# Projection stage of a hybrid attention kernel: first two tokens normalised one by one, batch steps put between products, loads and the latents' norm reordered

## Chip, cores and metric

One Trainium2 chip, eight NeuronCores, each running the same program on its own share of the queries and heads. The metric is the device time of one execution in microseconds, that of the slowest core.

## The reference, cut to what matters

```python
def rmsnorm(x, g):
    y = x * rsqrt(mean(x * x, axis=-1) + 1e-6)
    return y * g

def hybrid_layer(x, g_norm, w_in, kv_norm_g, ...):      # x: 16 meta tokens + 2048 frames, 1024 wide
    h = rmsnorm(x, g_norm)
    proj = h @ w_in                                      # columns of 14 parts
    (q_a, ckv, q_i, k_i, w_i, g_a, q_b, k_b, v_b, g_b, q_c, k_c, v_c, g_c) = split(proj)
    ckv = rmsnorm(ckv, kv_norm_g)                        # the 128-wide latents, 64 index keys beside them
    ...                                                  # sparse attention over latents, window attention,
    ...                                                  # stick-breaking attention, gates, output projection
```

A last RMS norm follows. The change concerns the first part alone: the norm of the tokens, their projection and the norm of the latents.

## The kernel before, in words

`project_tokens` (L148) does the projection. The tokens are taken in 20 tiles of 128, in ten batches of two: tiles 0 to 2 are the core's own tokens, tile 3 the 16 meta tokens, 4 to 19 the context. Each token tile goes through: its load on SyncE's queue into one of four places of `xt` (512 KB); the sum of squares on ScalarE (`squares`, L576, one per token, then one root for the batch, L579); mean, reciprocal and a Newton step on VectorE (`inverse_root`, L697 to L701) and the scaling by the inverse root and the gain row (L714, one per token; script step "stats" holds all of this); eight transposes on TensorE into two PSUM banks (step "tr", L470); a high part copied by ScalarE (L586) and a low part, the difference, by VectorE (L720; step "h"). Every product is made of three passes over such parts, high by high, low by high, high by low, eight slices deep: 24 matmuls.

The weights of the core's own columns come as 32 pieces: 30 tiles of 128x1024, and the two pieces (9 and 10) of the latents' weights. A piece is loaded raw by SyncE (L392) into one of four places, piece n after the low part of piece n-4; step "split" makes its high part on ScalarE (L599) and its low part on VectorE (L741). A "prod" step u is one product of own columns (L507; 256 columns wide, 400 for k_b and v_b, which are units 8 and 9; unit 10 is w_i, and 11 and 12 are transposes, v_rows and w_rows, L481). Its evacuation "evac" is a high part on ScalarE (L622, L618) and for some a low part on VectorE (L730) into one of three stage buffers, which GpSimd then stores (L437 to L446); unit u needs the store of unit u-3 to have landed. Product u waits for the evacuation of u-2, as two PSUM banks take turns. At evacuation 6 GpSimd also issues the load of the indexer's queries (`load_queries`, L102) ahead of its store.

The latents (steps "lat", 24 matmuls on one context or meta tile, L526) are copied out by ScalarE (L632); "lstat" takes their squares (L640), mean (L747), root (L644) and inverse; "lscale" scales them on ScalarE (L650); "latT" transposes them on TensorE (L539, L540), and "cev" takes high (L659, L660) and low parts (L756, L759), which SyncE stores (L141, L144). The first latents share one PSUM bank, so that a product waits for the copy of the one before it; later ones alternate between two.

The order of all this is one list, `script` (L217 to L272), and every engine, SyncE and GpSimd too, goes through it and issues its part of each step in that order. Batches 0 to 4 have own products between their steps (`own_at`; `spread` deals the steps out evenly between them), 5 to 9 have none. Before, batches 0 and 1 have their steps in one block, and those of batch 1 stand behind two of its products, so that product 6 is the first behind them:

```python
        if b < 2:
            before = 2 * b
            add_products(mine[:before])
            script += steps
            add_products(mine[before:])
            continue
```

Behind the projection come the keys and the choice, the stick-breaking attention, the softmax mixers and the output projection, all unchanged.

Of the kernel before, what the change touches and what calls it, by code (L numbers as in the profile page):

```python
# [147 lines left out]
def project_tokens(nc, ps, key_weights, t, h_hi, h_lo, plain, ki, qi, wi, key_raw, eye, scr, c_stored):  # L148
# [68 lines left out]
    script = [("stats", 0)]  # L217
# [18 lines left out]
    need_pieces(2)  # L236
    for b in range(BATCHES + 2):
# [16 lines left out]
        if b >= 3:  # L254
# [19 lines left out]
    with ExitStack() as ctx:  # L274
# [97 lines left out]
        def _(sp):  # L372
            def load_batch(b):
                for tok in range(BATCH * b, BATCH * b + BATCH):
# [188 lines left out]
        def _(act):  # L563
# [5 lines left out]
            def squares(b):  # L569
                for tok in range(BATCH * b, BATCH * b + BATCH):  # L570
# [6 lines left out]
                act.wait_ge(ms_done, b + 1)  # L577
                at = slice(BATCH * b, BATCH * b + BATCH)
# [84 lines left out]
            for what, i in script:  # L663
# [10 lines left out]
                elif what == "lstat":  # L674
                    latent_squares(i)
                elif what == "lscale":
# [5 lines left out]
        def _(dve):  # L682
# [20 lines left out]
            def normalise(b):  # L703
                at = slice(BATCH * b, BATCH * b + BATCH)
                dve.wait_ge(sq_done, BATCH * (b + 1))
                nc.vector.tensor_scalar(ssq[:, at], ssq[:, at], 1.0 / D_MODEL, EPS, ALU.mult, ALU.add).then_inc(ms_done, 1)
                dve.wait_ge(root_done, b + 1)
                inverse_root(ssq[:, at], root[:, at], inv[:, at], tmp[:, 0, :], tmp[:, 1, :]).then_inc(inv_done, 1)
                dve.wait_ge(inv_done, b + 1)
# [1843 lines left out]
```

## Time and profile before

| | us |
|---|---|
| median of 3 runs | 687.64 (685.67 to 690.89) |
| the execution profiled | 687.83 |
| span of its slowest core, core 3 | 686.1 |
| spans of the eight cores | 674.4 to 686.1 |

| engine, core 3 | busy us | share of the span |
|---|---|---|
| TensorE matmul | 622.0 | 91% |
| VectorE | 422.9 | 62% |
| ScalarE | 342.9 | 50% |
| GpSimd | 106.5 | 16% |

The span goes from a core's first instruction to its last; the time of the execution also holds what lies around it. Matmuls overlap, so that a busy TensorE can still be slow: the granted clock (PEclk) is 1.00 at full speed, 0.50 at half. In a row of the timeline the bracket says how long the engine had been idle before the instruction and what ended the wait; "x16" is that many instructions merged.

### The profile page before, as it was taken

Reading aid. Unit: us, or ns where it says so; the run is one execution under the profiler, and the core shown is the slowest. Engines: PE = TensorE matmul, PEld = TensorE weight load, DVE = VectorE, ACT = ScalarE, POOL = GpSimd, SP = SyncE. Lnnn points to the kernel's source line nnn. Section 1 sums busy time; section 2 is a strip of 40 time slices with the busy share of each in tenths; the row PEclk is TensorE's granted clock in tenths of the full one; section 3 lists DMA queues with packets and bytes.
Section 4 is the critical chain, followed back from the end, with each engine's and each line's share of the span. In section 5 each row is a group of like instructions: output and inputs, shape, how many; then the busy total and the mean of one; then the engine's idle time right before and its main releaser. Section 6 shows DMA issues by size and latency. Waiting matters only on the chain. (4 is left out here: it accounts for less than half of the span.)

```text
span 686.1 us, 11612 instructions; the slowest of 8 cores (674.4 to 686.1 us)
## 1 busy us (share of the span) xinstructions
PE 622.0 (91%) x4427; PEld 555.9 (81%) x4427; DVE 422.9 (62%) x710; ACT 342.9 (50%) x658; POOL 106.5 (16%) x95
## 2 busy tenths in 40 slices
PE   2868999997898999999999999899978989999895
PEld 1868999997787899998788888787757979887784
DVE  4662575547745746799999966666764435443344
ACT  4452665646655634144453134575656647556142
POOL 0222131210002110112005222220041510000000
PEclk9999999999999999999999999999999999999899
DMA  8878876633325261223203869799600200000081
GB/s 207 252 233 226 263 204 204 202 102 109 121 78 164 65 166 51 81 99 105 76 1 95 199 159 188 165 259 266 161 1 31 94 32 2 2 1 1 11 298 62
DMA packets 80839, 86.31 MB, mean 126 GB/s; under 512 B 9120, under 2 KB 70112, under 8 KB 79632
## 3 DMA queue, kind: packets, MB, share of 16 engines
q1 hardware_dynamic: 78368, 78.65, 41.2%
q0 software_dynamic: 2416, 6.91, 3.2%
q8 instruction: 36, 0.59, 0.4%
q14 instruction: 19, 0.16, 0.1%
HBM read 61.99 MB, written 18.30 MB: 117 GB/s over the span
## 5 line engine op out<-in xcount | busy, mean ns | idle before, releaser
L134 PE MATMUL first_ps<-h_hi,key_weights 128*128 128x416 f32 (+1 forms) x320 | 86.1, 350 | 2.4 <-PEq L274 1.9
L1077 PE MATMUL first_ps<-key_weights,h_hi 128*128 128x512 f32 (+1 forms) x272 | 85.2, 394 | 0.2 <-DVE m_stage L1305 0.2
L507 PE MATMUL first_ps<-h_hi 128*128 128x256 f32 (+1 forms) x240 | 72.0, 300 | 8.1 <-DVE p_stage L730 5.6
L507 PE MATMUL first_ps<-h_lo,h_hi 128*128 128x256 f32 (+1 forms) x240 | 70.2, 292 | 0.0
L507 PE MATMUL first_ps<-h_hi,h_lo 128*128 128x256 f32 (+1 forms) x240 | 69.7, 291 | 0.0
L134 PEld LDWEIGHTS first_ps<-h_hi,key_weights 128*128 128x128 f32 x320 | 58.7, 188 | 3.1 <-issue 2.9
L1077 PEld LDWEIGHTS first_ps<-key_weights,h_hi 128*128 128x128 f32 (+1 forms) x272 | 49.4, 182 | 13.4 <-issue 0.7
L1258 DVE TENSOR_SCALAR_CACHE_REDUCE plain_ki<-plain_first_keys,m_small 128x2064 f16<-128x2064 f32 x24 | 56.5, 2355 | 0.0
L1685 DVE TENSOR_TENSOR_SCAN m_rem<-m_rem,key_raw 128x1024 f32<-128x1024 f32 x16 | 36.6, 2287 | 31.7 <-ACT m_rem L1638 31.7
L134 PE MATMUL first_ps<-h_lo,key_weights 128*128 128x416 f32 (+1 forms) x160 | 55.9, 349 | 0.0
L507 PEld LDWEIGHTS first_ps<-h_hi 128*128 128x128 f32 x240 | 47.4, 197 | 8.9 <-issue 6.0
L1192 ACT ACTIVATE plain_qi<-m_row,m_small 128x1040 uint8<-128x1040 f32 x24 | 27.9, 1163 | 52.2 <-DVE m_small L1249 43.9
L1077 PE MATMUL first_ps<-key_weights,h_lo 128*128 128x512 f32 (+1 forms) x136 | 53.5, 393 | 0.0
L507 PEld LDWEIGHTS first_ps<-h_hi,h_lo 128*128 128x128 f32 x240 | 47.5, 198 | 0.0
L507 PEld LDWEIGHTS first_ps<-h_lo,h_hi 128*128 128x128 f32 x240 | 47.0, 196 | 0.0
L1995 PE MATMUL mixed_ps<-h_lo,a_qa 128*128 128x344 f32 (+1 forms) x240 | 43.5, 320 | 0.1
L2133 ACT ACTIVATE a_pT<-mixed_ps 128x512 f32<-128x512 f32 (+1 forms) x56 | 31.1, 595 | 24.9 <-PE mixed_ps L2030 17.0
L526 PE MATMUL first_ps<-p_lat_hi,h_hi 128*128 128x192 f32 (+1 forms) x136 | 37.5, 276 | 1.6 <-ACT p_latr L632 1.6
L1187 ACT ACTIVATE first_ps<-first_ps 128x688 f32<-128x688 f32 (+1 forms) x40 | 26.9, 672 | 24.1 <-PE first_ps L1167 23.4
L1995 PEld LDWEIGHTS mixed_ps<-h_lo,a_qa 128*128 128x128 f32 x240 | 34.8, 188 | 4.0 <-issue 1.9
L1125 POOL TENSOR_TENSOR key_weights<-key_raw,key_weights 128x1024 fp32r<-128x1024 f32 x6 | 14.5, 2424 | 145.9 <-ACT key_weights L1183 145.9
L526 PE MATMUL first_ps<-p_lat_hi,h_lo 128*128 128x192 f32 (+1 forms) x136 | 37.2, 273 | 0.0
(267 smaller groups left out, 1419.9 us busy)
## 6 DMA issues: line engine op xcount, KB each, us to landing
p_xt<-in_x SPq DMA_DIRECT2D x16, 512.0 KB, 6.1
plain_h_hi<-in_w_own SPq DMA_DIRECT2D x15, 512.0 KB, 7.3
plain_h_lo<-in_w_own SPq DMA_DIRECT2D x15, 512.0 KB, 6.8
s_k_c<-m_stage SPq DMA_DIRECT2D x32, 208.0 KB, 2.2
h_hi<-s_k_c SPq DMA_DIRECT2D x8, 516.0 KB, 15.1
key_raw<-in_w_key SPq DMA_DIRECT2D x8, 512.0 KB, 4.1
plain_h_lo<-in_w_out SPq DMA_DIRECT2D x8, 512.0 KB, 9.5
plain_h_lo<-plain_h_lo SPq DMA_DIRECT2D x16, 224.0 KB, 2.7
```

Source lines behind the costliest of these rows:

```text
L134: ins = nc.tensor.matmul(bank[:, 0:c1 - c0], w, h, start=k == 0 and j == 0, stop=k == KT - 1 and j == 2, skip_group_check=True)
L507: ins = nc.tensor.matmul(out, w, h, start=k == 0 and j == 0, stop=k == KT - 1 and j == 2)
L526: ins = nc.tensor.matmul(latent_bank(j), h, w, start=d == 0 and i == 0, stop=d == KT - 1 and i == 2)
L1077: ins = nc.tensor.matmul(out, h, w, start=k == 0 and j == 0, stop=k == KT - 1 and j == 2, skip_group_check=True)
L1125: nc.gpsimd.tensor_tensor(key_weights[:, n % 4, 1], w_raw[:], key_weights[:, n % 4, 0].bitcast(F32), ALU.subtract).then_inc(w_lo_done, 1)
L1187: nc.scalar.activation(slot(n), slot(n), ACT.Relu).then_inc(act_unit, 1)
L1192: nc.scalar.activation(junk, row(0), ACT.Sign, scale=-1.0, bias=mids[:, 0, k:k + 1], accum_out=up[:, 0, k:k + 1]).then_inc(counted, 1)
L1258: chain(nc.vector.tensor_scalar(order, row(1), mids[:, 1, k:k + 1], None, ALU.is_ge, ALU.add, accum_out=up[:, 1, k:k + 1]))
L1685: nc.vector.tensor_tensor_scan(upper[:, ::-1], upper[:, ::-1], hidden[:, ::-1], 1.0, ALU.mult, ALU.max).then_inc(upper_done, 1)
L1995: ins = nc.tensor.matmul(scores_of(u)[:, half, :], qa[:, x, h, q], ca[:, c, a:b], start=j == 0, stop=j == 2)
L2133: nc.scalar.activation(turned(b)[0:n, 0:w], ps[0:n, 4 + b % T_BANKS, 0:w], ACT.Copy).then_inc(act_T, 1)
```

## The change

The list of steps is made anew, the four engines' helpers are split to match it, and SyncE's first loads stand in another order. "stats" no longer scales: that is a step "xn" per token. Tokens 0 and 1 have a "stats" of their own each. "lstat" becomes "lsq" (squares, and the mean) and "lnorm" (root and inverse); from batch 5 on "lnorm" comes one batch later, and "lscale", "latT" and "cev" of a pair move behind the batch's latents' products.

```diff
     own_at = [list(range(FIRST_OWN))] + spread(list(range(FIRST_OWN, len(own))), OWN_UNTIL - 1)
-    script = [("stats", 0)]
+    stat_groups = [[0], [1]] + [list(range(BATCH * b, BATCH * b + BATCH)) for b in range(1, BATCHES)]
+    script = [x for tok in range(BATCH) for x in (("stats", tok), ("xn", tok))]
...
-    need_pieces(2)
+    for tok in range(BATCH):
+        script += [("tr", tok), ("h", tok)]
+        need_pieces(tok + 1)
     for b in range(BATCHES + 2):
         steps = []
         if b >= 3:
             steps.append(("lscale", b - 3))
-        if b < BATCHES:
+        alone = OWN_UNTIL <= b < BATCHES
+        if 1 <= b < BATCHES:
             for tok in range(BATCH * b, BATCH * b + BATCH):
                 steps += [("tr", tok), ("h", tok)]
-        if 3 <= b < BATCHES:
+        if OWN_UNTIL < b < BATCHES:
+            steps.insert(-2, ("lnorm", b - 3))
+        if alone:
+            steps.remove(("lscale", b - 3))
+        if 3 <= b < BATCHES and not alone:
             steps.append(("latT", b - 3))
         if b + 1 < BATCHES:
-            steps.append(("stats", b + 1))
+            steps += [("stats", b + 2)] + [("xn", tok) for tok in stat_groups[b + 2]]
+        if alone:
+            steps.append(("lscale", b - 3))
+        if b == BATCHES:
+            steps.insert(0, ("lnorm", b - 3))
         if 0 <= b - 2 < len(pairs):
-            steps += [("lat", j) for j in pairs[b - 2]] + [("lstat", b - 2)]
+            steps += [("lat", j) for j in pairs[b - 2]]
+            if alone:
+                steps += [("latT", b - 3), ("cev", b - 3)]
+            steps.append(("lsq", b - 2))
+            if not alone:
+                steps.append(("lnorm", b - 2))
...
-        if b >= 3:
+        if b >= 3 and not alone:
             steps.append(("cev", b - 3))
...
-        if b < 2:
-
-            before = 2 * b
-            add_products(mine[:before])
+        if b == 0:
             script += steps
-            add_products(mine[before:])
+            add_products(mine)
             continue
...
-            load_batch(0)
+            load_batch(0, [0])
             sp.dma_start(g_row[:], t["norm_g"].partition_broadcast(P)).then_inc(g_in, 16)
+            sp.dma_start(eye[:], t["ident"]).then_inc(eye_in, 16)
+            load_batch(0, [1])
             load_piece(0)
-            sp.dma_start(eye[:], t["ident"]).then_inc(eye_in, 16)
             load_piece(1)
+            load_piece(2)
+            load_batch(1)
             for dst, src in ((qs[:], t["q_scale"]), (kvg[:], t["kv_norm_g"])):
                 sp.dma_start(dst, src).then_inc(scale_in, 16)
-            load_piece(2)
-            load_batch(1)
             load_piece(3)
...
-            def squares(b):
-                for tok in range(BATCH * b, BATCH * b + BATCH):
+            def squares(i):
+                group = stat_groups[i]
+                for tok in group:
...
+            def latent_root(p):
                 act.wait_ge(lms_done, p + 1)
                 at, n = slice(pairs[p][0], pairs[p][-1] + 1), key_tile(lat_tiles[pairs[p][0]])[1]
                 nc.scalar.activation(lroot[0:n, at], lsq[0:n, at], ACT.Sqrt).then_inc(lroot_done, 1)
...
+            def scale_token(tok):
+                if tok == 0:
                     dve.wait_ge(g_in, 16)
...
```

The remaining lines move the bodies of the helpers into the new ones and name them at the new steps. The list that comes out, for batch 1:

```
before: prod4 evac3 split6 prod5 evac4 split7 tr2 h2 tr3 h3 stats(4,5) prod6 evac5 split8 prod7 evac6 split9
        prod8 evac7 split10 split11 prod9 evac8 split12 split13 prod10 evac9
after:  tr2 prod4 evac3 split6 h2 prod5 evac4 split7 tr3 prod6 evac5 split8 h3 prod7 evac6 split9
        prod8 evac7 split10 stats(4,5) split11 prod9 evac8 split12 split13 xn4 prod10 evac9 xn5
```

and for batch 7:

```
before: lscale4 tr14 h14 tr15 h15 latT4 stats(16,17) lat9 lat10 lstat5 cev4 keyload0
after:  tr14 h14 lnorm4 tr15 h15 stats(16,17) xn16 xn17 lscale4 lat9 lat10 latT4 cev4 lsq5 keyload0
```

## Rows read from the trace of the kernel before

**Rows 1.** Cores view: span of a core, mean granted clock.

```profile
core 3: 686.1 us, clock 0.983
```

**Rows 2.** Windows view, core 3: stretch, length, busy time and count by engine.

```profile
100.00:140.00 40.00, 39.49 (x341) 39.19 (x339) 22.98 (x37) 22.24 (x45) 7.77 (x11) 1.00 0.64 199
140.00:180.00 40.00, 33.35 (x287) 31.78 (x286) 24.15 (x62) 24.37 (x67) 2.12 (x3) 1.00 0.36 119
```

**Rows 3.** Timeline, core 3, 5 to 19.1 us: start, length, engine, line.

```profile
8.16 1.06 ACT L576 ACTIVATE p_junk<-p_xt 128x1024 bf16<-128x1024 f32 x1 [1.60 <-DMA p_xt<-in_x_own]
...
11.14 2.48 DVE L714 SCALAR_TENSOR_TENSOR p_xt<-p_xt,p_inv,p_g_row 128x1024 f32<-128x1024 f32 x2 [0.41 <-DMA p_g_row<-in_norm_g]
...
12.94 3.67 PE L470 MATMUL first_ps<-eye,p_xt 128*128 128x128 f32 x16 [12.94 <-DMA eye<-in_ident]
...
19.07 0.58 PE L507 MATMUL first_ps<-h_hi 128*128 128x256 f32 x1 [2.46 <-DVE h_lo L720]
```

**Rows 4.** TensorE's waits, core 3, first products.

```profile
37.46 0.36 PE L507 MATMUL first_ps<-h_hi 128*128 128x256 f32 x1 [1.17 <-DVE p_stage L730]
...
49.41 0.55 PE L507 MATMUL first_ps<-h_hi 128*128 128x256 f32 x1 [4.44 <-DVE p_stage L730]
...
69.60 0.38 PE L481 MATMUL first_ps<-eye,p_stage 128*16 128x128 f32 x1 [3.28 <-ACT p_stage L622]
```

**Rows 5.** ScalarE and VectorE ahead of the stall at 49.41.

```profile
36.36 0.38 ACT L622 ACTIVATE p_stage<-first_ps 128x256 fp32r<-128x256 f32 x1 [4.43 <-PE first_ps L507]
...
42.48 1.06 ACT L576 ACTIVATE p_junk<-p_xt 128x1024 bf16<-128x1024 f32 x1
...
46.34 2.48 DVE L714 SCALAR_TENSOR_TENSOR p_xt<-p_xt,p_inv,p_g_row 128x1024 f32<-128x1024 f32 x2
```

**Rows 6.** Weight piece 13: its issue on SyncE and its split on ScalarE.

```profile
51.78 0.55 SPq L392 DMA_DIRECT2D plain_h_lo<-in_w_own  x1
...
68.10 1.06 ACT L599 ACTIVATE h_hi<-plain_h_lo 128x1024 fp32r<-128x1024 f32 x1 [8.08 <-DMA plain_h_lo<-in_w_own]
```

**Rows 7.** Windows view, core 3: last three columns PEclk, DMA share, GB/s.

```profile
42.00:48.00 6.00, 2.97 (x24) 2.77 (x24) 4.07 (x10) 5.42 (x11) 0.00 (x0) 1.00 1.00 305
48.00:54.00 6.00, 4.59 (x27) 4.62 (x27) 3.75 (x5) 0.16 (x1) 4.31 (x6) 0.72 0.22 72
54.00:68.00 14.00, 12.32 (x79) 11.34 (x78) 4.21 (x5) 3.32 (x5) 2.32 (x4) 1.00 1.04 263
```

**Rows 8.** DMA view, 50 to 72 us: KB each, us to landing.

```profile
qi<-s_q_i POOLq DMA_DIRECT2D x2, 512.0 KB, 12.0
```

**Rows 9.** Groups of lines, 170.5 to 180.6 us: busy us, mean ns of one.

```profile
L586 ACT ACTIVATE h_hi<-first_ps 128x1024 fp32r<-128x1024 f32 x4 | 3.8, 1008 | 0.0
...
L720 DVE TENSOR_TENSOR h_lo<-first_ps,h_hi 128x1024 fp32r<-128x1024 f32 x2 | 2.4, 1220 | 1.0 <-ACT h_hi L586 1.0
...
L650 ACT ACTIVATE p_latr<-p_latr,p_linv 128x128 f32<-128x128 f32 x2 | 0.7, 393 | 0.4 <-DVE p_linv L701 0.4
```

**Rows 10.** Timeline, core 3, the batches of context tokens.

```profile
153.31 0.33 PE L526 MATMUL first_ps<-p_lat_hi,h_hi 128*128 128x192 f32 x1 [1.09 <-ACT p_latr L632]
...
166.42 0.77 PE L470 MATMUL first_ps<-eye,p_xt 128*128 128x128 f32 x5 [0.81 <-DVE p_xt L714]
...
171.32 1.05 ACT L576 ACTIVATE p_junk<-p_xt 128x1024 bf16<-128x1024 f32 x1
...
173.73 0.17 DVE L706 TENSOR_SCALAR p_ssq<-p_ssq 128x2 f32<-128x2 f32 x1 [0.83 <-ACT p_junk L576]
...
175.17 2.48 DVE L714 SCALAR_TENSOR_TENSOR p_xt<-p_xt,p_inv,p_g_row 128x1024 f32<-128x1024 f32 x2
...
176.51 1.09 PE L470 MATMUL first_ps<-eye,p_xt 128*128 128x128 f32 x8 [0.81 <-DVE p_xt L714]
...
190.26 0.33 PE L539 MATMUL first_ps<-eye,p_latr 128*128 128x128 f32 x1 [1.38 <-ACT p_latr L650]
```

**Rows 11.** Windows view of the latents' products (line 526) alone.

```profile
160.00:170.00 10.00, 5.58 (x48) 5.44 (x48) 1.00 0.45 146
```

More of the change, by code:

```diff
@@ L372, in _, with load_batch @@
         def _(sp):
-            def load_batch(b):
-                for tok in range(BATCH * b, BATCH * b + BATCH):
+            def load_batch(b, toks=None):
+                for tok in toks or range(BATCH * b, BATCH * b + BATCH):
                     s = tok % (2 * BATCH)
@@ L567, in _ @@
             act.wait_ge(zeroed, 2)
-            def squares(b):
-                for tok in range(BATCH * b, BATCH * b + BATCH):
+            def squares(i):
+                group = stat_groups[i]
+                for tok in group:
                     s = tok % (2 * BATCH)
@@ L673, in _ @@
                     take_latent(i)
-                elif what == "lstat":
+                elif what == "lsq":
                     latent_squares(i)
+                elif what == "lnorm":
+                    latent_root(i)
                 elif what == "lscale":
@@ L701, in inverse_root, with normalise @@
                 return nc.vector.tensor_tensor(y, y, a, ALU.mult)
-            def normalise(b):
-                at = slice(BATCH * b, BATCH * b + BATCH)
-                dve.wait_ge(sq_done, BATCH * (b + 1))
+            def normalise(i):
+                at = slice(stat_groups[i][0], stat_groups[i][-1] + 1)
+                w = len(stat_groups[i])
+                dve.wait_ge(sq_done, at.stop)
                 nc.vector.tensor_scalar(ssq[:, at], ssq[:, at], 1.0 / D_MODEL, EPS, ALU.mult, ALU.add).then_inc(ms_done, 1)
-                dve.wait_ge(root_done, b + 1)
-                inverse_root(ssq[:, at], root[:, at], inv[:, at], tmp[:, 0, :], tmp[:, 1, :]).then_inc(inv_done, 1)
-                dve.wait_ge(inv_done, b + 1)
-                if b == 0:
+                dve.wait_ge(root_done, i + 1)
+                inverse_root(ssq[:, at], root[:, at], inv[:, at], tmp[:, 0, 0:w], tmp[:, 1, 0:w]).then_inc(inv_done, 1)
+                dve.wait_ge(inv_done, i + 1)
+            def scale_token(tok):
+                if tok == 0:
                     dve.wait_ge(g_in, 16)
-                for tok in range(BATCH * b, BATCH * b + BATCH):
-                    x = xt[:, tok % (2 * BATCH), :]
-                    nc.vector.scalar_tensor_tensor(out=x, in0=x, scalar=inv[:, tok:tok + 1], in1=g_row[:], op0=ALU.mult,
-                                                   op1=ALU.mult).then_inc(xn_done, 1)
+                x = xt[:, tok % (2 * BATCH), :]
+                nc.vector.scalar_tensor_tensor(out=x, in0=x, scalar=inv[:, tok:tok + 1], in1=g_row[:], op0=ALU.mult,
+                                               op1=ALU.mult).then_inc(xn_done, 1)
             def low_tokens(tok):
@@ L741, in low_weights, with latent_mean, latent_inverse @@
                 nc.vector.tensor_tensor(lo, raw(n), hi.bitcast(F32), ALU.subtract).then_inc(w_lo_done, 1)
[L743 removed]
+            def latent_mean(p):
+                at, n = slice(pairs[p][0], pairs[p][-1] + 1), key_tile(lat_tiles[pairs[p][0]])[1]
+                dve.wait_ge(lsq_done, lat_before[p + 1])
+                nc.vector.tensor_scalar(lsq[0:n, at], lsq[0:n, at], 1.0 / P, EPS, ALU.mult, ALU.add).then_inc(lms_done, 1)
+            def latent_inverse(p):
                 at, n = slice(pairs[p][0], pairs[p][-1] + 1), key_tile(lat_tiles[pairs[p][0]])[1]
                 w = len(pairs[p])
[L746 to L747 removed]
                 dve.wait_ge(lroot_done, p + 1)
@@ L764, in _ @@
                     normalise(i)
+                elif what == "xn":
+                    scale_token(i)
                 elif what == "h":
@@ L770, in _ @@
                     low_part(i)
-                elif what == "lstat":
-                    latent_norm(i)
+                elif what == "lsq":
+                    latent_mean(i)
+                elif what == "lnorm":
+                    latent_inverse(i)
                 elif what == "cev":
```

7 lines of the change are left out of this document (2 added, 5 removed).

## The prediction

> **What bounds the kernel now.** I read the cores first: core 3 is the slowest, 686.1 us [rows 1], and the execution profiled took 687.83, so 1.7 us lie around the span; the median of the runs shown is 687.64, the same within 0.2 us. No core waits for another, so what core 3 gains the kernel gains, unless another core comes out last. The chain of waits follows only the last stage, which the change doesn't touch, so I went on with the windows. Everything edited lies in the projection, roughly the first 200 us. There TensorE works 39.49 of 40 us from 100 to 140, but 33.35 of 40 from 140 to 180 [rows 2], and it has long waits earlier: until 12.94 and 19.07 at the start [rows 3], then 1.17, 4.44 and 3.28 us [rows 4]. The later stages start at the projection's end and are not edited: a microsecond of TensorE idle removed here, with nothing put in its place, is one off the time. So I ask of each idle stretch what ends last there.
>
> **The start.** Before, the loads land in the order they are issued: token 1 at 8.16, the gain row at 11.14, the identity at 12.94 [rows 3]. Now the gain row and identity go ahead of token 1. The same bytes stand ahead, so token 1 lands near where the gain row did, 11.1, plus some 0.3 for the identity: 11.4. From there token 1 is a chain by itself: squares 1.25, its mean, root and inverse 1.45 (171.32 to 173.73 is two squares, 173.73 to 175.17 the rest [rows 10]), scaling 1.24 (half of 2.48), eight transposes 1.85 (half of 3.67 [rows 3]), high part 1.0, low part 1.2 [rows 9], and about 0.2 between engines: 11.4 + 8.2 = 19.6 against 19.07, 0.5 later. Token 0's normalisation and the first piece's split are now early, but wait beside the chain. Were token 1 to land at 8.2 as before, the product would start 3.2 earlier, at 16.4; so -2.7 to +0.5. Neither reaches the end, I think: evacuation 3 was at 36.36 after ScalarE had idled 4.43 [rows 5], its product long done by the pace below; it needs the stage buffer of unit 0, whose store is behind the loads. That wait swallows a shift of either sign. I take 0.
> The Trainium skill ("DMA: Bandwidth & Descriptors", Queues, rings and completion order) says that each DMA engine consumes one queue's descriptors in ring order. The three landings above agree, and it speaks against this reordering of loads: by it the first product is 0.5 later, by independent transfers 2.7 earlier.
>
> **The second batch between the products.** Before, ScalarE did two high parts, then two squares from 42.48 and their root before evacuation 5, and VectorE did the scaling from 46.34 to 48.8 before its low half [rows 5]; product 7 stood 4.44 us, until 49.41 [rows 4]. The granted clock fell to 0.72 of full over 48 to 54 [rows 7]. New: transposes 2, high part 2, transposes 3, high part 3 stand one to a product, and the squares of tokens 4 and 5 come after product 8. A product of 256 columns takes 40/341 us x 24 = 2.8 (I use 2.9, a few records being missing). Product 5 still starts about 37.4, since evacuation 3 is the same; then 5 to 40.3, transposes 3 to 41.2, 6 to 44.1, 7 from 44.1 to 47.0 (5.3 us ahead of 49.41), the two 400-column products 8 and 9 at 2.8 x 400/256 = 4.4 each to 55.8, w_i to 58.6. ScalarE per product: one evacuation 0.4, one split 1.05, one high part 1.0: 2.5 under 2.9. The squares with root (2.7) and two splits fall beside the long products: 5.2, under the 8.8 they span. So that stall goes.
>
> **What is late next: piece 13.** The 3.28 us before 69.60 came from ScalarE, in order behind the split of piece 13, for which it waited 8.08 until 68.10; the piece had been issued at 51.78 [rows 6], 16.3 us earlier. The DMA engines were busy 1.00 from 42 to 48 and 1.04 from 54 to 68, but 0.22 from 48 to 54 [rows 7]: SyncE waited for VectorE's low parts, stuck behind the scaling. Now the split of piece 9 is done at 46.9 (evacuation 6 at 44.2, high 45.6, low 46.9) and piece 13 is issued at 47.0. Bytes to be moved from 42 until it has landed: pieces 11 to 13 and two tokens at 512 KB, piece 10 at 288 KB, the stores of units 4 to 7 at 256 KB each, and the queries' load, 2 x 512 KB [rows 8]: 5.0 MB. At 263 GB/s [rows 7] that is 19 us, landing at 61; at 305, 58.4. A third way: 68.1 less the idle 0.78 x 6 = 4.7 gives 63.4. I take 61, between them.
> The edit adds a wait here: the scaling of token 4 ("xn", 4) now stands on VectorE behind the low part of piece 13, and TensorE's transposes of token 4 wait for it; behind these in its queue is everything else. From 61.0: high 1.05, low 1.25, scaling 1.25, 0.1, transposes 0.9 make 65.6, where v_rows starts, against 69.60: **4.0 us gained**, not the 5.3 and more that the stall gave. TensorE would stand from 58.6 to 64.7, so the clock falls again and gives nothing back. Bounds: landing at 63.4 leaves 1.6; at 58.4, 6.6; if DMA is no limit, 69.6 - 59.5 = 10.1.
> The Trainium skill (same page and section) says that each DMA engine takes turns between queues, packet by packet. Piece 13 took 16.3 us for 512 KB while the queries' load on GpSimd's queue took 12.0, so this trace agrees. By turns the full 5.0 MB counts; if SyncE's queue were served alone, 2.9 MB would be down by 53 and the 10.1 would stand.
>
> **From 70 to 147** TensorE is full before and I see no step moved past an evacuation by more than its slack of one product (2.9): 0, with bounds of -1 to +1.
>
> **The batches without products (5 to 9).** One period is 176.51 - 166.42 = 10.1 us, with TensorE waiting 0.81 for the scaling and 1.02 for the latents' scaling [rows 10]. What goes: the latents' root no longer stands on ScalarE and VectorE between two squares and the next high part. The new loop of batches 7 and 8, from squares to squares: two squares 2.4, mean to inverse 1.45, two scalings 2.5, last transposes 0.1 + 0.9, ScalarE's high part 1.0 with 0.25 ahead of it: 8.6 us. Against it TensorE needs 1.85 for transposes, 5.6 for two latents [rows 11], 0.4 for theirs: 7.85. ScalarE: 2.0 + 2.6 + 0.7 + 0.6 + 0.8 + 0.9 = 7.6. VectorE: low parts 2.4, normalisation 3.9, the inverse 1.0, cst 0.9, two means 0.3: 8.5. So 8.6, with VectorE right behind; 1.5 off each of two batches.
> Batch 5 gets longer: its second latents' product waited 1.09 until 153.31 for the first one's copy [rows 10], as they still share a bank; the copy now stands behind two latent scalings too (0.4 each, overlapped 0.7 [rows 9]), and the latents' transposes 0.4 no longer run ahead: +1.0. Batch 6 ran from 156.0 (153.31 + 2.7) to 166.42, 10.4; it now inherits squares 1.0 late and takes 9.1: -1.3. At batch 9 the wait of 1.38 [rows 10] goes, as the latents' transposes come last: -1.4. Sum: 1.0 - 1.3 - 3.0 - 1.4 = **4.7 us gained**; bounds: 0 (VectorE's order stretches the loop back to 10.1) and 8 (every batch at TensorE's 7.85).
>
> **Sum.** 0 + 4.0 + 0 + 4.7 = 8.7 us; 687.83 - 8.7 = 679.1.
>
> **The rivals.**
> A. Piece 13 doesn't bind: its load lands by 56. For: the DMA engines' idle was caused by late issue. Against: 1.04 busy afterwards, and 5.0 MB to move. Gain 10.1 + 4.7: 673.0.
> B. The batches without products gain nothing, VectorE being full. For: 8.5 of 8.6. Against: rows show it idle 0.83 and more per batch before. Gain 4.0: 683.8.
> C. Slower: the earlier stores and the queries' load hold piece 13 up, and token 4's scaling behind it passes the delay to TensorE in full, 1 us per us. For: order on VectorE. It decides when the piece lands after 61 + 8.7 = 69.7, 22.7 us from its issue, against 16.3 before; at 74 it costs 4.3: 692.1.
> D. The changed start goes through to the end, as if the store of unit 0 moved with it: +0.5 to -2.7, so 679.6 to 676.4; it changes no sign.
>
> **How the numbers follow.** Forecast with D, 679.1, chance 0.65 (own range 675.5 to 682); A 0.12; B 0.18; C 0.05. About 1% (6.9 us) is what a measurement can tell from no change. Faster by over 1% needs under 681.0: five sixths of the forecast's share, all of A and 0.04 of B, 0.70. Slower by over 1%: C, less 0.01 for its small outcomes, 0.04. The rest 0.26. Range for 8 in 10: 673 to 685, which leaves out C and the outer part of A and B.
>
> **What would show it.** No wait before product 7, which starts near 44; a wait of about 6 us before the transposes of token 4, ending near 65, with piece 13's split at 61; first product between 19 and 20; batches 7 and 8 at 8.6 apart, batch 5 longer than before; the rest shifted as a whole. Wrong would be a piece 13 landing before 57 or after 65, batches still 10 apart, or a later stage taking longer by what the projection gained.

## The result, and the profile after

| | before | after |
|---|---|---|
| median of 21 executions | 687.51 us | 686.71 us |
| ratio to before, 95% interval | | 0.9958 (0.9938 to 0.9977) |
| the execution profiled | 687.83 us | 686.12 us |
| spans of the eight cores | 674.4 to 686.1 us | 673.2 to 684.3 us |

In some executions a few cores show a lower mean clock and a longer span (in the profiled one of e_head_only cores 2 and 3, at 0.94 with 703.5 and 700.9 us beside 679 to 690), and the ratios and means below leave these executions out, so that a ratio needn't be the quotient of two medians. The change gains 0.42%, 2.9 us, with 1.6 to 4.3 inside the interval: a third of the 8.7 us forecast. The median of 686.71 lies outside the range of 673 to 685; by the ratio the time is 684.6, just inside it. A second measurement of the same kernel gave 0.9994 (0.9970 to 1.0019): the gain is small enough to be missed.

The cores view of after. Core 3, the slowest before with 686.1 [rows 1], is now in the middle; core 4 comes out last.

```profile
core 0: 681.1 us, clock 0.978
...
core 3: 678.2 us, clock 0.986
core 4: 684.3 us, clock 0.975
```

Core 3 gained 7.9 us of the 8.7 forecast for it, but that is in part luck: 5.3 of it lie in the projection (the table below) and 2.6 in later stages, which the change leaves alone. Core 0 lost 6.7 (674.4 to 681.1). So the numbers come from all eight cores, at three marks: TensorE's start of v_rows; the first product of the keys' stage, behind an idle stretch of 1.94 us in every core and kernel (the projection's end); and the span.

| core | 0 | 1 | 2 | 3 | 4 | 5 | 6 | 7 | mean |
|---|---|---|---|---|---|---|---|---|---|
| v_rows, before | 63.5 | 67.9 | 64.5 | 69.6 | 69.2 | 65.3 | 68.7 | 64.3 | 66.6 |
| v_rows, after | 68.5 | 65.6 | 65.0 | 68.2 | 68.9 | 67.9 | 66.6 | 69.4 | 67.5 |
| projection's end, before | 200.2 | 206.2 | 202.1 | 207.7 | 205.7 | 201.9 | 207.0 | 201.5 | 204.0 |
| projection's end, after | 202.2 | 199.7 | 198.4 | 202.4 | 203.0 | 201.2 | 200.4 | 203.0 | 201.3 |

The projection is 2.7 us shorter on the mean, and the stages behind it took 475.6 before and 476.9 after: the gain isn't given back later (measured again, they took 475.9), it is made small in the projection itself, and unevenly. Every mark is of one execution. How far a mean of eight such marks can be trusted shows where two kernels are one and the same program so far: e_queries_late and e_queries_end, below, start v_rows at 62.2 and 60.8 on the mean. A difference of under 1.5 us between two such means tells little by itself.

**The head, core 3.** TensorE's timeline: start, length, and in the bracket the idle time before with what ended it.

```profile
9.29 1.94 PE L485 MATMUL first_ps<-eye,p_xt 128*128 128x128 f32 x8 [9.29 <-DVE p_xt L736]
...
19.24 0.58 PE L522 MATMUL first_ps<-h_hi 128*128 128x256 f32 x1 [2.37 <-DVE h_lo L742]
...
53.46 0.42 PE L522 MATMUL first_ps<-h_hi 128*128 128x400 f32 x1 [3.02 <-DVE h_lo L763]
...
66.45 1.97 PE L485 MATMUL first_ps<-eye,p_xt 128*128 128x128 f32 x8 [4.07 <-DVE p_xt L736]
```

The first product starts at 19.24, against 19.07 before [rows 3] and 19.6 forecast; the stall of 4.44 us at product 7 [rows 4] is gone. In its place stand 3.02 us before product 9, for a weights' low part, and 4.07 before the transposes of token 4, for its scaling. ScalarE and VectorE say why.

```profile
48.22 1.05 ACT L592 ACTIVATE p_junk<-p_xt 128x1024 bf16<-128x1024 f32 x1
...
50.95 1.04 ACT L615 ACTIVATE h_hi<-plain_h_lo 128x1024 fp32r<-128x1024 f32 x1
...
57.46 1.06 ACT L615 ACTIVATE h_hi<-plain_h_hi 128x1024 fp32r<-128x1024 f32 x1 [5.08 <-DMA plain_h_hi<-in_w_own]
...
62.89 1.06 ACT L615 ACTIVATE h_hi<-plain_h_lo 128x1024 fp32r<-128x1024 f32 x1 [4.37 <-DMA plain_h_lo<-in_w_own]
```

```profile
52.09 1.22 DVE L763 TENSOR_TENSOR h_lo<-plain_h_lo,h_hi 128x1024 fp32r<-128x1024 f32 x1
...
63.98 1.23 DVE L763 TENSOR_TENSOR h_lo<-plain_h_lo,h_hi 128x1024 fp32r<-128x1024 f32 x1 [4.20 <-ACT h_hi L615]
...
65.12 2.47 DVE L736 SCALAR_TENSOR_TENSOR p_xt<-p_xt,p_inv,p_g_row 128x1024 f32<-128x1024 f32 x2
```

The squares of tokens 4 and 5 (48.22 and after) stand ahead of the split of piece 11 (50.95), whose low part ends at 53.3: product 9 waits for that. Then ScalarE waits 5.08 us for piece 12's load and 4.37 for piece 13's, which is split at 62.89, against 68.10 before [rows 6]. The scaling of tokens 4 and 5 comes behind piece 13's low part, at 65.12. Piece 13 was issued at 45.88 (forecast 47.0, before 51.78), three microseconds after the queries' load:

```profile
45.88 1.10 SPq L406 DMA_DIRECT2D plain_h_lo<-in_w_own  x1
...
42.76 1.68 POOL L102 DMA_DIRECT2D qi<-s_q_i  x2
```

The windows of core 3 that answer to [rows 7] and [rows 2] (last three columns: granted clock, DMA share, GB/s). The idle DMA of 48 to 54, 0.22 before, is 1.03 now, and the load still takes 17.0 us from issue to split. The clock over 54 to 68, 1.00 before, is 0.78; and from 140 to 180 TensorE works 36.32 us, against 33.35.

```profile
48.00:54.00 6.00, 2.98 (x17) 2.67 (x16) 3.66 (x10) 4.05 (x8) 1.42 (x2) 1.00 1.03 199
54.00:68.00 14.00, 9.93 (x54) 8.88 (x53) 4.84 (x4) 2.76 (x4) 0.71 (x1) 0.78 0.98 303
140.00:180.00 40.00, 36.32 (x304) 35.10 (x303) 26.26 (x64) 27.55 (x70) 1.41 (x2) 0.96 0.40 130
```

**The batches, core 3.** The transposes that start batches 5, 6, 7, 8 and 9, and the wait inside batch 5.

```profile
145.83 1.91 PE L485 MATMUL first_ps<-eye,p_xt 128*128 128x128 f32 x16
...
152.50 0.33 PE L541 MATMUL first_ps<-p_lat_hi,h_hi 128*128 128x192 f32 x1 [2.10 <-ACT p_latr L648]
...
157.23 1.99 PE L485 MATMUL first_ps<-eye,p_xt 128*128 128x128 f32 x16
...
166.00 2.29 PE L485 MATMUL first_ps<-eye,p_xt 128*128 128x128 f32 x16 [1.01 <-DVE p_xt L736]
...
174.44 2.29 PE L485 MATMUL first_ps<-eye,p_xt 128*128 128x128 f32 x16 [0.37 <-DVE p_xt L736]
...
182.87 2.29 PE L485 MATMUL first_ps<-eye,p_xt 128*128 128x128 f32 x16 [0.37 <-DVE p_xt L736]
```

```profile
150.00:152.40 2.40, 0.40 (x4) 0.23 (x3) 1.16 (x7) 2.12 (x6) 0.00 (x0) 1.00 0.80 202
152.40:155.00 2.60, 2.50 (x18) 2.53 (x19) 2.56 (x3) 0.00 (x0) 0.00 (x0) 0.80 0.61 243
155.00:158.00 3.00, 3.00 (x19) 2.93 (x19) 0.06 (x1) 0.86 (x3) 0.00 (x0) 0.60 0.00 0
```

| batch, core 3 | before | forecast | after |
|---|---|---|---|
| 5 | 8.8 | 9.8 | 11.4 |
| 6 | 10.4 | 9.1 | 8.8 |
| 7, 8 | 10.1 | 8.6 | 8.4 |
| 9 to the keys' stage | 21.1 | 19.7 | 19.5 |

The loop comes out as worked out, and on all eight cores within 0.1 us. Batch 5 doesn't (11.3 to 11.5 by core): behind the wait of 2.10 us (1.09 before [rows 10]) the granted clock fell to 0.60 over 155 to 158, of which the forecast knew nothing.

### The profile page after: what moved, and what is told of

The parts are those of the page before. It is cut to its first block and busy times, and to the rows that moved or that the text cites. A ratio compares the mean times of both kernels' runs of the same rounds, so it can differ in the third digit from the quotient of the medians.

```text
span 684.3 us, 11622 instructions; the slowest of 8 cores (673.2 to 684.3 us)
## 1 busy us (share of the span) xinstructions
PE 623.4 (91%) x4427; PEld 556.7 (81%) x4427; DVE 421.8 (62%) x716; ACT 343.0 (50%) x659; POOL 112.8 (16%) x95
## 5 line engine op out<-in xcount | busy, mean ns | idle before, releaser
L522 PE MATMUL first_ps<-h_hi,h_lo 128*128 128x256 f32 (+1 forms) x240 | 68.9, 287 | 0.0
L485 PE MATMUL first_ps<-eye,p_xt 128*128 128x128 f32 (+1 forms) x160 | 24.3, 304 | 19.9 <-DVE p_xt L736 19.6
L1617 PE MATMUL first_ps<-eye,m_rem 128*128 128x128 f32 (+1 forms) x208 | 30.6, 277 | 8.9 <-ACT m_pT L1681 5.1
L485 PEld LDWEIGHTS first_ps<-eye,p_xt 128*128 128x128 f32 (+1 forms) x160 | 20.3, 159 | 22.3 <-DVE p_xt L736 12.9
```

The source lines that it names most:

```text
L485: ins = nc.tensor.transpose(dst[:, k, :], xt[0:n, tok % (2 * BATCH), P * k:P * k + P], eye[0:n, 0:n])
L522: ins = nc.tensor.matmul(out, w, h, start=k == 0 and j == 0, stop=k == KT - 1 and j == 2)
L1617: ins = nc.tensor.transpose(bank[0:n, P * i:P * i + P], rem[w % REMS][:, c0:c0 + n], eye[:])
```

## The experiments

Twelve kernels ran, in four groups, each beside its own executions of before. "End" is the mean of the projection's end over the eight cores of the profiled execution, "piece 13" the mean start of its split, where the order of the splits is the change's or before's. The ratio follows the one slowest core, and so is coarse. "Spans" is finer: the mean of the eight cores' spans over all executions that count, less the same of before's executions beside it, in us, with a 95% interval. (For the change's first measurement before's spans aren't on record.)

| kernel | ratio to before (95%) | spans | end | v_rows | piece 13 |
|---|---|---|---|---|---|
| before | 1 | 0 | 204.0 | 66.6 | 64.8 |
| the change | 0.9958 (0.9938 to 0.9977) | | 201.3 | 67.5 | 62.2 |
| e_change_again | 0.9994 (0.9970 to 1.0019) | -1.6 ± 1.0 | 201.2 | 67.4 | 62.2 |
| e_tail_only | 0.9929 (0.9903 to 0.9955) | -4.6 ± 1.0 | 200.3 | 67.4 | 65.8 |
| e_head_only | 1.0019 (0.9992 to 1.0046) | +2.8 ± 1.0 | | | |
| e_splits_behind | 0.9900 (0.9851 to 0.9949) | -7.4 ± 2.8 | 195.2 | 60.3 | |
| e_queries_late | 0.9866 (0.9822 to 0.9911) | -8.7 ± 0.8 | 194.9 | 62.2 | 57.1 |
| e_stats_behind | 0.9978 (0.9951 to 1.0004) | -2.4 ± 0.9 | 200.7 | 66.8 | 61.4 |
| e_before_queries_late | 0.9973 (0.9950 to 0.9995) | -0.8 ± 0.7 | 202.0 | 64.6 | 58.0 |
| e_batch5 | 0.9952 (0.9926 to 0.9977) | -3.3 ± 0.9 | 199.8 | 67.0 | 61.7 |
| e_both | 0.9959 (0.9934 to 0.9985) | -5.1 ± 1.2 | 199.7 | 59.8 | |
| e_queries_end | 0.9861 (0.9835 to 0.9887) | -10.6 ± 1.2 | 193.7 | 60.8 | 55.2 |
| e_best | 0.9861 (0.9829 to 0.9892) | -9.9 ± 2.0 | 192.4 | 58.0 | |
| e_xn_early | 0.9912 (0.9883 to 0.9940) | -6.4 ± 1.2 | 198.7 | 65.1 | 63.5 |

**The two halves of the change, each alone.** Theory: the batches' half pays and the head's half pays nothing, as its stall is replaced by the wait behind piece 13. e_tail_only keeps before's head and loads and takes the new order of batches 5 to 9 alone; e_head_only is the other half.

```diff
e_head_only, from the change:
-        alone = OWN_UNTIL <= b < BATCHES
+        alone = False
-        if OWN_UNTIL < b < BATCHES:
-            steps.insert(-2, ("lnorm", b - 3))
-        if b == BATCHES:
-            steps.insert(0, ("lnorm", b - 3))
```

> The kernel before with only the order of batches 5 to 9 of the change (loads, first tokens and batches 0 to 4 as before). Theory: the two parts of the change work apart, and the later batches' part is worth what the two traces show between the latents' first 0.5 us wait and the projection's end: 96.2 us before, 92.3 after, so 3.9 us on every core, all kept to the end: the time 687.5 - 3.9 = 683.6, ratio 0.994. Rival, given back later: the projection ends 3.9 us earlier but the stages after it take as much longer (their mean over the cores went from 475.6 to 476.9 with the change), ratio 0.998 to 1.000.

> The change with batches 5 to 9 in the order of before (loads, first tokens and batches 0 to 4 as changed). Theory: the stall before product 7 is gone but its time is spent in front of product 9 and of token 4's transposes, behind piece 13; at the first latents' wait the cores stood on average 1.1 us later than before, so the ratio is 1.000 to 1.003. Rival, the head gives the 4 us that were predicted and the later batches give nothing: ratio 0.994.

Measured: 0.9929 and 1.0019. The batches' half alone gains 4.9 us by the ratio and 4.6 by the spans. The head's half doesn't gain: by the ratio it can't be told from nothing, by the spans it loses 2.8 (the interval is 1.8 to 3.8). The two add up to -1.8, and all of the change measures -1.6: so the whole is worth less than its better half because the other half costs time. Of the profile of e_head_only I read cores 4 to 7 alone: there the projection ends at 207.9 on the mean, against 204.0 on the same four in before. With before's head TensorE's stall of 4.45 us is there again, and yet v_rows starts at 67.4 on the mean (66.6 in before itself), no later than with the new head. The theory of both holds.

**The wait behind piece 13, taken away by order.** The queue of VectorE needn't have piece 13's low part ahead of token 4. e_splits_behind moves the two scalings ahead of split 12, and splits 12 and 13 behind the copies of tokens 4 and 5; product 13 is the first that needs piece 12, product 14 the first that needs piece 13.

```diff
+    for tok in (4, 5):
+        script.remove(("xn", tok))
+    at = script.index(("split", 12))
+    script[at:at] = [("xn", 4), ("xn", 5)]
+    for n, behind in ((12, ("h", 4)), (13, ("h", 5))):
+        script.remove(("split", n))
+        script.insert(script.index(behind) + 1, ("split", n))
```

> The change with the scalings of tokens 4 and 5 ahead of the split of piece 12, and the splits of pieces 12 and 13 behind the high parts of tokens 4 and 5. Theory, the queue position decides: ScalarE and VectorE stand at piece 13 ahead of evacuation 9 and token 4's scaling, so TensorE's wait of 4 to 8 us before token 4's transposes goes; piece 12 (landed at 54 to 59) is needed near 62 and piece 13 at 65, when they are there. The projection ends 4 to 6 us earlier than with the change, the time is near 680, ratio 0.988 to 0.991. Rival, DMA bound: the wait moves to product 13 or 14 with nearly its whole length, ratio 0.994 to 0.996.

Measured: 0.9900, end at 195.2, 6.1 us earlier than the change. TensorE's timeline on core 3: the wait before token 4 is gone, and one of 2.08 is left before product 13, for the split of piece 12 itself. The rival, that the wait moves there with nearly its whole length, is out.

```profile
52.74 0.42 PE L530 MATMUL first_ps<-h_hi 128*128 128x400 f32 x1 [1.73 <-DVE h_lo L771]
...
65.00 0.55 PE L530 MATMUL first_ps<-h_hi 128*128 128x256 f32 x1 [2.08 <-DVE h_lo L771]
```

**The same wait, taken away by the transfer.** The queries' load is 2 x 512 KB on GpSimd's queue. e_queries_late issues it at evacuation 14 instead of 6, some 27 us later; nothing on the engines is reordered.

```diff
+    QUERIES_AT = 14
-                    if i == QUERIES_STORED:
+                    if i == QUERIES_AT:
...
-                        for u in range(i - 2 * STAGES + 1, i - STAGES + 1):
+                        for u in range(QUERIES_STORED - 2 * STAGES + 1, QUERIES_STORED - STAGES + 1):
```

> The change with the queries' load (1 MB on GpSimd's queue) issued at evacuation 14 instead of 6. Theory: it shares the DMA engines with pieces 11 to 13, so without it piece 13 lands 3 to 4 us earlier (mean of the cores 62.2 with the change, 58.5 expected), token 4's transposes start as much earlier and the time is 2.5 to 4 us under the change's, ratio 0.990 to 0.992. Rival, the pieces on SyncE's queue wait for their own issue or for one another only: landing within 1 us of the change, ratio 0.996.

Measured: 0.9866; piece 13 is split at 57.1 on the mean, 5.1 us earlier, and the end comes at 194.9, 6.4 earlier, more than I expected. The piece is issued no earlier (at 45.6 on the mean, 45.0 in the change), so it is the load beside it that held it up. An estimate from the load's size, 1.05 MB at 263 to 305 GB/s [rows 7], gives 3.4 to 4.0 of the 5.1 us; what makes the rest stays open. On core 3 token 4 waits 0.32 us instead of 4.07, and its transposes take 1.09 instead of 1.97, the clock having stayed up:

```profile
61.27 1.09 PE L486 MATMUL first_ps<-eye,p_xt 128*128 128x128 f32 x8 [0.32 <-DVE p_xt L737]
```

**Is the new wait before product 9 an addition?** e_stats_behind puts the squares of tokens 4 and 5 behind split 11.

```diff
+    script.remove(("stats", 3))
+    script.insert(script.index(("split", 11)) + 1, ("stats", 3))
```

> The change with the squares of tokens 4 and 5 behind the split of piece 11 instead of ahead of it. Theory: product 9 needs piece 11, so its wait of 1.7 to 3 us near 50 goes to near 0, but TensorE then only comes earlier to the wait for piece 13, which starts as before; the projection ends within 1 us of the change's (mean 201.3), ratio 0.995 to 0.997. Rival, these waits add up: the projection ends 2 us earlier, ratio 0.993.

Measured: 0.9978, end 0.6 us earlier. On core 3 the wait before product 9 is 0.49 instead of 3.02, and the one before token 4 is 8.28 instead of 4.07: what is saved at the first is waited at the second, as both stand ahead of one transfer. The theory holds.

```profile
50.68 0.42 PE L525 MATMUL first_ps<-h_hi 128*128 128x400 f32 x1 [0.49 <-DVE h_lo L766]
...
66.38 1.97 PE L488 MATMUL first_ps<-eye,p_xt 128*128 128x128 f32 x8 [8.28 <-DVE p_xt L739]
```

**The queries' load moved in the kernel before.** The same edit, at evacuation 14, on before. If the stall before product 7 only covers the transfer there, moving the load must give little as long as the stall stays.

> The kernel before with only the queries' load issued at evacuation 14 instead of 6. Theory, the load delays piece 13 in the kernel before too: its split (mean 64.8 before) comes 4 to 5 us earlier, but TensorE waits behind it only 0 to 3.3 us there (mean 1.4), so the gain is bounded by that and the clock it costs: 1 to 3 us, ratio 0.996 to 0.998. Rival, the load costs the same 6 us whatever the order: ratio 0.991.

Measured: 0.9973, end 2.1 us earlier. Piece 13 is split at 58.0 with no wait for its load on core 3, and v_rows starts 2.1 us earlier, at 64.6, held by TensorE's own order. The theory holds. With the batches' gain taken off this (3.7, the difference of before's and e_tail_only's ends), before's head with the late load would end at 198.3; the new head with it ends at 194.9, 3.4 us earlier. By the spans it is -4.6 - 0.8 = -5.4 against -8.7, 3.3 us. So the new head does pay once the load is out of its way. With the load where it was it loses: 200.3 against 201.3 by the ends, 1.0 us, and -4.6 against -1.6 by the spans, 3.0. (Both differences of spans are good to 1.4 us.)

**Batch 5.** The wait for the first latents' copy, shortened: the latents' scaling that stands ahead of it on ScalarE goes behind it.

```diff
+    script.remove(("lscale", 2))
+    script.insert(script.index(("lat", 5)) + 1, ("lscale", 2))
```

> The change with the scaling of latent pair 2 behind the copy of latent 5 instead of ahead of it (batch 5 alone). Theory: the wait before the second latents' product goes from 2.10 back to about 1.4 us, the clock stays full behind it, and batch 5 takes 9.5 to 10.2 us instead of 11.4; the projection ends 1.2 to 1.9 us earlier, ratio 0.993 to 0.994. Rival, only the order matters and not the clock: 0.7 us.

Measured: 0.9952, end 1.5 us earlier. Of these 1.5, 0.5 are there at v_rows already and 0.9 lie in batch 5 (11.4 to 10.6 on the mean). The wait falls from 2.10 to 1.52; batch 5 lasts 9.3 on core 3 and 10.9 on core 0. The windows of core 0, then of core 3, behind that wait:

```profile
152.00:154.00 2.00, 2.00 (x11) 2.00 (x11) 2.00 (x2) 0.00 (x0) 0.00 (x0) 0.50 0.93 377
...
152.00:154.00 2.00, 2.00 (x20) 2.00 (x20) 1.96 (x3) 0.00 (x0) 0.00 (x0) 1.00 0.77 315
```

With a wait of the same length, the clock is 0.50 on one and 1.00 on the other. e_tail_only has the pair too, at 2.10 us: batch 5 takes 9.84 us on core 3, at full clock, which is the 9.8 forecast, and 12.7 on core 0, at half. So the shorter wait gives 0.6 by itself, and the clock decides the rest. My theory, that the clock stays full behind the shorter wait, held on core 3 alone: on the seven others batch 5 took 10.4 to 10.9.

**Both cures together.** e_both is e_splits_behind with the load at evacuation 14.

> The change with both edits of the splits' and the queries' experiments. If both remove the same wait (TensorE behind piece 13), the second adds little: the projection ends 0 to 2 us before the better of the two (mean 194.9), ratio 0.984 to 0.987. If they remove different ones, it ends 4 us before it, ratio 0.981.

Measured: 0.9959, end at 199.7: worse than either alone, which neither theory had. Up to v_rows it is the best of all (59.8). Then on six of eight cores TensorE waits 2.9 to 4.4 us at 86 to 90, and on the same six ScalarE has waited 4.2 to 7.7 us for a piece. Core 3, TensorE and ScalarE:

```profile
90.54 0.55 PE L531 MATMUL first_ps<-h_hi 128*128 128x256 f32 x1 [3.97 <-DVE p_stage L761]
...
85.88 1.06 ACT L624 ACTIVATE h_hi<-plain_h_hi 128x1024 fp32r<-128x1024 f32 x1 [5.27 <-DMA plain_h_hi<-in_w_own]
```

SyncE's issues of pieces around it, and two windows, of the same core:

```profile
52.93 1.45 SPq L415 DMA_DIRECT2D plain_h_lo<-in_w_own  x1
...
64.83 0.54 SPq L415 DMA_DIRECT2D plain_h_hi<-in_w_own  x1
```

```profile
60.00:64.00 4.00, 3.02 (x27) 2.52 (x24) 1.56 (x2) 2.99 (x6) 0.00 (x0) 1.00 0.00 0
68.00:86.00 18.00, 18.00 (x158) 17.98 (x158) 7.41 (x13) 6.68 (x14) 3.89 (x6) 0.97 1.03 271
```

The postponed splits free the weights' places late: SyncE issues nothing between 54.4 and 64.8 and DMA stands at 0.00 from 60 to 64. Then pieces, tokens and the queries' load (issued at 70.92) come together, and the share is 1.03 for 18 us. e_splits_behind has the same gap in the issues (61.6 to 64.9), but its queries' load is over by then; e_queries_late has the load at the same place (70.06) and its splits early, and no core waits over 0.93 us for a piece from 70 to 92. Only the two together collide. That is the fault of before's stall, moved 20 us on.

**The load at the end.** e_queries_end issues it at the last evacuation, 32, with the change otherwise as it is; e_best adds the three edits of order to that (e_splits_behind, e_stats_behind, e_batch5). e_change_again is the change itself, on the same chip as these two.

> The change with the queries' load at the last evacuation (32), among the batches without products, instead of 6. Theory: piece 13 comes as early as with the load at evacuation 14 (mean split 57.1), no store stands behind the load while products run, so the projection's end is at or under the 194.9 of that run and the ratio 0.985 to 0.988. Rival, the load now delays the tokens of batches 6 to 9 or the next stage: end later than 197, ratio 0.990 or more.

> The change with all four edits: scalings of tokens 4 and 5 and the splits of pieces 12 and 13 moved, squares behind piece 11's split, batch 5's latent scaling behind the copy, the queries' load at evacuation 32. Theory, after the waits before products 9 and 86 to 90 and token 4 nothing else of the projection stands: TensorE's work sets it, its end near 191 to 193, ratio 0.980 to 0.984. Rival, DMA: the pieces' loads cannot come faster, a wait for piece 13 or 14 takes the place, end 194 or more, ratio 0.986 or more.

> The changed kernel once more, unaltered, beside the two that follow: ratio 0.994 to 0.998 as before; projection's end near 201.3 on the mean of the cores; its later stages between 475.5 and 477.5, which tells whether the 1.4 us that they seemed to take longer than in the kernel before belong to the change or to the single execution.

Measured: 0.9861, 0.9861 and 0.9994. In e_change_again the projection ends at 201.2 again, while the ratio is above the 0.994 to 0.998 that I expected, with an interval that overlaps it. e_queries_end, with a median of 677.94 us, is 1.39% or 9.6 us below before, and faster than both kernels by intervals that don't touch. Core 3's only wait between 50 and 100 us, and ScalarE's for piece 13:

```profile
52.09 0.42 PE L523 MATMUL first_ps<-h_hi 128*128 128x400 f32 x1 [3.62 <-DVE h_lo L764]
...
54.80 1.06 ACT L616 ACTIVATE h_hi<-plain_h_lo 128x1024 fp32r<-128x1024 f32 x1 [2.84 <-DMA plain_h_lo<-in_w_own]
```

e_best has the order of e_both without its wait at 86 to 90 on core 3, the load being away. It ends the projection 1.3 us earlier still, at 192.4, and gains nothing: its stages behind took 479.7 us, against 476.1. Both the ratios and the spans call the two kernels the same. Whether the later stages eat the gain or only did in this one execution stays open.

**The order alone, without moving a transfer or a split.** e_xn_early is the first four lines of the diff of e_splits_behind.

> The change with only the scalings of tokens 4 and 5 ahead of the split of piece 12; the splits stay where they are. Theory: TensorE no longer waits for piece 13's low part (1.2 us), the scaling (1.3) and then the transposes (0.9 to 2.0), but still for evacuation 9 behind piece 13's high part on ScalarE, so v_rows starts about 0.5 + 1.1 us after the piece's split begins instead of 3.6 plus the transposes: the projection ends 2.5 to 4 us earlier than the change's 201.2 and later than the 195.2 with the splits moved too, ratio 0.991 to 0.994. Rival, the scaling's place costs nothing, as everything there waits for DMA: end within 1 us of the change's.

Measured: 0.9912, end at 198.7, 2.6 us earlier than the change, while piece 13 is split 1.3 us later. From that split to v_rows it takes 1.5 us on the mean, against 5.3 in the change (67.5 less 62.2) and 1.8 before. On core 3 v_rows itself waits now, for evacuation 9, which is behind piece 13 on ScalarE as it was before:

```profile
66.37 0.28 PE L501 MATMUL first_ps<-eye,p_stage 128*16 128x128 f32 x1 [3.02 <-ACT p_stage L643]
```

## Why the prediction was wrong

The outcome, within 1% of before, had been given a chance of 0.26; the forecast of 679.1 and the 0.70 for faster by over 1% missed. Step by step:

**The start: 0.** Right on the mean. The first product came at 19.24 for 19.6 on core 3 (18.2 on the mean, 18.5 before), and evacuation 3 swallowed the shift: it came at 34.3 on the mean, 34.6 before. On core 3 it was 1.1 us earlier than before and on core 0 3.3 later, differences of single executions that run on into what follows. Token 1's squares began at 10.99, behind the gain row and the identity; the forecast had its landing at 11.4. The Trainium skill ("DMA: Bandwidth & Descriptors", Queues, rings and completion order) has each DMA engine consume a queue in ring order; by that rule the product is 0.5 later than before, by independent transfers at 16.4. On core 3 the trace agrees with the rule; by core the product came between 16.7 and 19.2.

**"So that stall goes."** It went, but the step said that nothing else is late before piece 13. Product 9 was: I counted ScalarE's work per product (5.2 us under 8.8) and not its order, in which two squares stand ahead of the split that product 9 needs. This cost 3.02 us of waiting on core 3, 1.7 to 3.0 by core, and next to nothing of time (0.6 by e_stats_behind): taken away, it comes back in the wait behind it.

**Piece 13 lands at 61.0, v_rows at 65.6.** The mechanism is right: piece 13 is the bound, the scaling of token 4 passes it on, and rival A (no bound by DMA) is out. Both sizes are short. On core 3 the split began at 62.89, 1.9 late, in the range of 58.4 to 63.4 but at the late end; and from 61.0 I counted 4.6 us to v_rows, where it took 5.3 (62.89 to 68.22), since eight transposes took 1.97 at half clock for 0.9. I had said that the clock falls again there and put no price on it. So 69.60 - 65.6 = 4.0 became 69.60 - 68.22 = 1.4.

**"What core 3 gains the kernel gains, unless another core comes out last."** This is the step that failed, and it made the larger part of the miss; with it fails the term that stood on it, the 4.0 us of the head. v_rows at 69.6 was core 3's value in one execution; the mean of the cores was 66.6. Before, cores 0, 2 and 7 didn't wait for piece 13 at all; core 0's rows of before, TensorE and then ScalarE:

```profile
45.82 0.55 PE L507 MATMUL first_ps<-h_hi 128*128 128x256 f32 x1 [4.45 <-DVE p_stage L730]
...
63.45 0.28 PE L481 MATMUL first_ps<-eye,p_stage 128*16 128x128 f32 x1
...
61.95 1.06 ACT L599 ACTIVATE h_hi<-plain_h_lo 128x1024 fp32r<-128x1024 f32 x1 [5.20 <-DMA plain_h_lo<-in_w_own]
```

and of after:

```profile
52.23 0.42 PE L522 MATMUL first_ps<-h_hi 128*128 128x400 f32 x1 [1.86 <-DVE h_lo L763]
...
66.77 1.97 PE L485 MATMUL first_ps<-eye,p_xt 128*128 128x128 f32 x8 [7.09 <-DVE p_xt L736]
...
63.21 1.06 ACT L615 ACTIVATE h_hi<-plain_h_lo 128x1024 fp32r<-128x1024 f32 x1 [4.09 <-DMA plain_h_lo<-in_w_own]
```

Core 0's stall of 4.45 us is gone too, but the piece comes 1.3 us later than before, though issued 2.4 us earlier (45.81 for 48.19), and the 5.3 us from it to v_rows, 1.8 before on the mean, are waited in full: 7.09 in all. This core lost 5.1 us up to v_rows. Over eight cores piece 13 came 2.6 us earlier (64.8 to 62.2) and the way from it to v_rows grew by 3.5 (1.8 to 5.3): 0.9 lost, where I had 4.0 gained. (The head alone over many executions, e_head_only by the spans, loses 2.8; so the 0.9 is, if anything, too small.) Of these 4.9 us, 3.0 lie in the starting value (69.6 for 66.6) and 1.9 in the sizes: 1.2 for the landing (62.2 for 61.0), 0.7 for the way behind it. That core 3 stands for nothing but its own execution, the spans show: in the 77 executions of before that the experiments compare with it was the slowest core in 7, and its span went from 672.7 to 689.4. The slowest span there is 5.7 us above the mean of the eight on average (3.2 to 9.1).

Nor are the eight cores eight separate draws. In before v_rows starts 4.0 to 5.1 us apart on the two cores of each pair 0-1, 2-3, 4-5 and 6-7 (4.3 to 6.3 in e_tail_only, but 1.3 to 2.7 in e_before_queries_late), and they are 2.6 to 3.7 apart already at evacuation 3, here on ScalarE of cores 0 and 1:

```profile
32.21 0.38 ACT L622 ACTIVATE p_stage<-first_ps 128x256 fp32r<-128x256 f32 x1 [2.30 <-DMA s_q_i<-p_stage]
...
35.35 0.39 ACT L622 ACTIVATE p_stage<-first_ps 128x256 fp32r<-128x256 f32 x1 [3.55 <-DMA s_q_i<-p_stage]
```

Over the 77 executions the two spans of a pair go against each other (correlations of -0.40 to -0.53; between cores of different pairs -0.22 to 0.18). One core of a pair comes early and the other late, by turns. What they share no run here shows. The means of the pairs in before, 65.7 to 67.2, are much alike, and 69.6 was the late half of its pair. Cores 0 and 7 were early in before and late in after, so part of what they lost is that turn. Early compared with early, the mean of v_rows went from 64.4 to 66.3, and late with late from 68.9 to 68.8. Two other kernels bear it out: e_tail_only, with before's head, has 64.6 and 70.2, e_change_again 66.2 and 68.6. The new head costs the early cores, which hardly waited for piece 13 before, some 1.8 us, and gives the late ones 0.1 to 1.6, nowhere 4.0.

Two prices that the forecast hadn't are shown by runs: the order behind piece 13 costs 2.6 us of projection (e_xn_early; 4.8 by the spans, -6.4 against -1.6), the queries' load beside pieces 12 and 13 6.4 to 7.6 (e_queries_late, e_queries_end). With the load gone the new head is worth about 3.4 us, with it less than nothing (the comparison under e_before_queries_late). The Trainium skill (the same page and section) has each DMA engine take turns between queues; the prediction used this for the sum of bytes, and the runs agree in direction: with the load gone from beside it, piece 13 came 5.1 and 7.0 us earlier, more than the 3.4 to 4.0 that its bytes give.

**70 to 147 us: 0.** From v_rows to the first latents' short wait near 110 it took core 3 41.9 us both times, and 41.1 and 41.5 on the mean. Right, within 0.4; what follows that wait, up to the projection's end, took 96.3 before and 92.2 after.

**The batches: 4.7 gained.** The loop was right, 8.4 for 8.6; so were batch 6 and the end (-1.6 each, for -1.3 and -1.4). Batch 5 cost 2.6 instead of 1.0: the wait was foreseen, the fall of the clock behind it not. With 1.6 off batch 6, 3.3 off batches 7 and 8 and 1.6 off the end, 3.9 were gained on core 3, and 4.1 (96.3 - 92.2) on the mean; e_tail_only's end says 3.7. The term is 0.6 to 1.0 too large. Head and batches together: 0.9 + 0.4 lost, 4.1 gained, 2.8, near the 2.9 by which the kernel is faster by its first ratio. That they meet so closely is luck: measured again the kernel gains 0.4 by the ratio and 1.6 by the spans.

**The rivals.** B (683.8) has the nearest time and the wrong reason: it let the batches gain nothing and the head gain 4.0, and the runs show the reverse. C, slower, has the right mechanism: the queries' load holds piece 13 up, and the scaling passes it on (what the earlier stores do was not tried). Its point of decision was a piece landing at 69.7, worked out from core 3's v_rows. For core 0, with v_rows at 63.45, the same working gives 63.45 - 4.6 + 4.7 = 63.6, and with the 5.3 and 3.9 that were measured 62.1; the piece was split at 63.21, and the core's projection ended 2.0 us later than before. C came true on core 0 and on core 7 (1.5 later), in part by their turn in the pair, and I had given it 0.05 after reading another.

## What to carry to other kernels

Read every term of a sum on all cores of a program before it is added to the kernel's time: the slowest core of one execution is a draw, and a wait found there may be absent on its neighbours. A stall that goes is worth only what the next transfer leaves of it, so move the transfers that have time first (here one load of 1 MB, first read by TensorE 163 us after its issue), then the order; and an edit of order that delays the freeing of buffers makes a pile of transfers further on, as in e_both. Behind a new wait, count both prices: the order of what stands in the queue, and the clock that may fall.

## What I had not expected of the hardware

The granted clock after one and the same idle stretch differs between cores: behind 1.52 us on core 0 and 1.53 on core 3 of e_batch5 it was 0.50 and 1.00, behind 2.10 in e_tail_only 0.50 and 1.00 again, and it made 1.6 and 2.9 us of difference in one batch. What decides it no run here shows. And issuing itself can be held up while the DMA engines are full: over 48 to 54 and 54 to 68, with DMA shares of 1.03 and 0.98, on core 3 of after SyncE's issue of the piece behind 13 took 7.59 us, of the one after it 3.93, where an issue takes 0.54 otherwise.

```profile
42.30 0.54 SPq L406 DMA_DIRECT2D plain_h_hi<-in_w_own  x1
...
49.14 7.59 SPq L406 DMA_DIRECT2D plain_h_hi<-in_w_own  x1
...
56.77 3.93 SPq L406 DMA_DIRECT2D plain_h_lo<-in_w_own  x1
```
